# Separate buffers for modulation-weight rows and a reordered first mixer in a two-block transformer kernel

### What does this kernel compute?

```python
mod_x = silu(c) @ mod_w[layer] + mod_b[layer]          # 1024 x 6144, two layers
mod_c = silu(c_ctx) @ mod_w[layer] + mod_b[layer]
hx, hc = x * (1 + scm_x) + shm_x, ctx * (1 + scm_c) + shm_c
mix_c, mix_x = even_mixer(hc, hx, ...)                 # layer 0: gated linear attention + differential attention
#   low-rank gate: z = (h @ w_in[:, 1536:1568]) @ w_gate2 + b_gate
x = layer_norm(ALPHA * x + gm_x * mix_x)
x = layer_norm(ALPHA * x + gf_x * swiglu(x * (1 + scf_x) + shf_x))
# the second model: mod = silu(c_2) @ w_ada + b_ada    # 1024 x 9216
```

### What was edited?

- Rows leave the RW ring. Three slots of their own (MW) serve them; the first 16 have 16 places, 13 of them in tiles that are not in use yet. SyncE fetches a later row when the row three before it has been used.
- SyncE issues four rows, x, eight rows, one weight panel and four rows, in this order; the context tokens follow later. ScalarE issues the 19 small vector loads.
- CS holds 32 columns instead of 2, so a row's sums fill all 128 partitions and one copy brings them to rowb.
- The narrow gate product (32 columns of weights) is done in plain fp32 in four partition groups, its weights in a place of their own; gate1 adds the four with a four times repeated second matrix. It comes after q instead of before.
- In the first mixer, the g products go from the state steps to the gate steps; the gate steps of VectorE are cut into three; the lambda load of the second mixer comes two steps later.
- Weight prefetch counts panels alone; GpSimd and the others hold back panel splits in the state steps (calm). The scratch for dynamic transfers is 1024 bytes.

```diff
+class Rows:
+    DEEP, FIRST = 3, 16
+    def place(self, n):
+        if self.DEEP <= n < 14:
+            return self.k.A[:, 7168 + 1024 * (n - 3):8192 + 1024 * (n - 3)]
+        if 14 <= n < self.FIRST:
+            return self.k.TM[:, 1024 * (n - 14):1024 * (n - 13)]
+        return self.k.MW[:, n % self.DEEP, :]
...
+    def fetch(self, y, at):
+        while self.FIRST <= y.done_row < len(self.src):
+            n = y.done_row
+            was = n - self.DEEP if n >= self.FIRST + self.DEEP else n % self.DEEP
+            if self.step[was] >= at:
+                return
+            y.wait_ge("pe.row", was)
+            y.done_row += 1
+            y.dma(self.place(n), self.src[n]).then_inc(self.event(n), n, by=16)
...
+            k.rows.first(y, 4)
+            self.tokens(y, "x", 1024, 4)
+            k.rows.first(y, 12)
+            k.w.fetch(y, 1)
+            k.rows.first(y, 16)
...
-            num, raw = k.w.whole(p, w[kk * 128:kk * 128 + 128, c * 1024:c * 1024 + 1024].rearrange(
-                "(k p) n -> p k n", k=1), 1024)
+            raw = k.rows.place(i)
+            p.wait_ge(k.rows.event(i), i)
             p.wait_ge("s.cs", x)
             for j in range(4):
-                last = p.mm(k.banks.of("mod", b)[32 * j:32 * j + 2, 0:256], k.CS[:, x, kk, :],
+                last = p.mm(k.banks.of("mod", b)[32 * j:32 * j + 32, 0:256], k.CS[:, x, kk, :],
                             raw[:, 256 * j:256 * j + 256], kk == 0, kk == 7)
...
-            for j in range(4):
-                r = slice(32 * j, 32 * j + 2)
-                last = s.copy(k.rowb[r, :], k.banks.of("mod", b)[r, 0:256])
-            last.then_inc("s.row", b).frees("mod", b)
+            s.copy(k.rowb[:, :], k.banks.of("mod", b)[:, 0:256]).then_inc("s.row", b).frees("mod", b)
...
-            lin(p, k, Product(("gla", "r"), [wp(w, 1536, 32)], hs, 8, cover(NT), ht_ready(k, "mix0"), 32))
+            for half in range(2):
+                for kk in range(8):
+                    q = kk % 4
+                    ready(p, c0, c1, kk)
+                    last = p.mm(pv[32 * q:32 * q + 32, c0:c1], self.W1[:, kk, :], hs[half][:, kk, c0:c1].bitcast(F),
+                                half == 0 and kk < 4, half == 1 and kk > 3)
...
-        out = self.one("state 0", "g 1")
-        for x in range(1, 11):
+        out = []
+        for x in range(11):
             out += self.one(f"state {x}") + (mod if x % 2 else [])
...
+    order = start[0:2] + [("mod", 16)] * 4 + start[2:10] + [("mod", 16)] * 12 + [(pro, "late")] + gla[0].first() + [("mod_end", 16)]
+    order += lift[0:2] + early[0] + start[10:14] + lift[2:] + early[1] + [("mark", "gla.start")] + gla[0].one("r 0", "r 1")
...
+            k.rows.fetch(y, i)
             k.w.fetch(y, k.w.upto(i, 4))
```

More of the change, by code:

```diff
@@ L78, in __init__ @@
         self.who, self.real, self.k, self.book, self.seen, self.event = who, real, k, k.book, {}, None
-        self.done_hi = self.done_lo = self.done_in = 0
+        self.done_hi = self.done_lo = self.done_in = self.done_row = 0
     def wait_ge(self, name, *key):
@@ L217, in __init__ @@
     def __init__(self, k):
[L218 to L229, removed]
+        self.k, self.specs, self.asked, self.used, self.through = k, [], 0, {}, []
+        self.counting, self.left, self.calm, self.begin = False, {}, {}, (0, 0, 0)
     def panel(self, p, nk, *cuts):
@@ L247, in upto @@
         n = self.through[i]
+        if i < self.begin[0 if ahead == 4 else 1]:
+            ahead = 0
+        elif i < self.begin[2]:
+            ahead = min(ahead, 1)
         while n < len(self.specs) and n < self.through[i] + 4 and ahead and self.left.get(n - 4, -1) < i - (
                 self.calm.get(i, 0) if ahead < 4 else 0):
-            ahead -= n not in self.plain
+            ahead -= 1
             n += 1
@@ L273, in split_hi @@
             s.done_hi += 1
-            if n in self.plain:
-                continue
             nk, width, _ = self.specs[n]
@@ L286, in split_lo @@
             e.done_lo += 1
-            if n in self.plain or self.lo_name(n) != f"w.lo_{e.who}":
+            if self.lo_name(n) != f"w.lo_{e.who}":
                 continue
@@ L293, in split_lo, with __init__, event, first @@
                  ALU.subtract).then_inc(self.lo_name(n), n)
+class Rows:
+    DEEP, FIRST = 3, 16
+    def __init__(self, k):
+        self.k, self.src, self.step = k, [], {}
+    def place(self, n):
[4 more added lines that the diff above has]
+        return self.k.MW[:, n % self.DEEP, :]
+    def event(self, n):
+        return f"mw.at{n}" if self.DEEP <= n < self.FIRST else f"mw.in{n % self.DEEP}"
+    def first(self, y, upto):
+        while y.done_row < upto:
+            n = y.done_row
[3 more added lines that the diff above has]
+        while self.FIRST <= y.done_row < len(self.src):
+            n = y.done_row
+            was = n - self.DEEP if n >= self.FIRST + self.DEEP else n % self.DEEP
+            if self.step[was] >= at:
+                return
+            y.wait_ge("pe.row", was)
+            y.done_row += 1
+            y.dma(self.place(n), self.src[n]).then_inc(self.event(n), n, by=16)
 def wp(w, c0, n, r0=0, nk=8):
@@ L428, in steps, with tokens @@
     def steps(self):
-        return [(self, "vec")] + [(self, "x", i) for i in range(8)] + [(self, "ctx", i) for i in range(8)]
+        return [(self, "cc"), (self, "vec")] + [(self, "x", i) for i in range(8)] + [(self, "ctx", i) for i in range(4)]
     def sync(self, y, step, *a):
         k = self.k
-        if step == "vec":
+        if step == "cc":
             y.dma(k.CC[:, :, :], k.con["base"].rearrange("p (c n) -> p c n", c=4)).then_inc("in.cc", 0, by=16)
[L435 to L440, removed]
+            k.rows.first(y, 4)
[3 more added lines that the diff above has]
+            k.rows.first(y, 16)
+        elif step == "late":
+            self.tokens(y, "ctx", 5120, 2)
+    def tokens(self, y, name, at, n):
+        y.dma(self.k.A[:, at:at + n * D].rearrange("p (i c) -> p i c", c=D),
+              self.k.a[name].rearrange("o (i p) c -> p (o i) c", p=128)).then_inc(f"in.{name}", 0, by=16)
     def tensor(self, p, step, *a):
@@ L450, in tensor @@
             last.then_inc("pe.tr", "vec")
+        if step not in ("x", "ctx"):
             return
@@ L456, in tensor @@
         p.wait_ge(f"in.{step}", 0)
-        for x in range(n):
-            last = p.tr(pv[:, x * 128:(x + 1) * 128], stage[:, x, i * 128:(i + 1) * 128])
+        for x in range(4):
+            m = i if step == "x" else 2 * i + x // 2
+            last = p.tr(pv[:, x * 128:(x + 1) * 128], stage[:, x % n, m * 128:(m + 1) * 128])
         last.then_inc("pe.tr", "tok", step, i)
@@ L464, in vector @@
             v.ms(k.A[:, 0:640], 0.0).then_inc("v.zero", 0)
-            v.ms(k.rowb[:, :], 0.0).then_inc("v.rowb", 0)
+            v.ms(k.CS[:, :, :, :], 0.0).then_inc("v.cs", 0)
             v.ms(k.ones[:, :], 1.0)
@@ L476, in scalar @@
         if step == "vec":
+            s.wait_ge("v.zero", 0)
+            for dst, src in self.items:
+                s.dma(dst, src).then_inc("in.vec", 0, by=16)
             s.wait_ge("v.vec", 0)
+            s.wait_ge("v.cs", 0)
             for x in range(2):
@@ L480, in scalar @@
                 s.act(k.CS[:, x, :, 1], k.vec(("c_ctx", "c_ctx2")[x], 0, 8), ACT.Silu).then_inc("s.cs", x)
+        if step not in ("x", "ctx"):
             return
         i, = a
-        c0, c1, _, _ = X if step == "x" else C
         s.wait_ge("pe.tr", "tok", step, i)
-        s.act(k.XT[:, i, c0:c1], k.banks.of("tok", step, i)[:, 0:c1 - c0], ACT.Copy, scale=ALPHA).then_inc(
-            "s.tok", step, i).frees("tok", step, i)
+        if step == "x":
+            s.act(k.XT[:, i, 0:512], k.banks.of("tok", step, i), ACT.Copy, scale=ALPHA).then_inc(
+                "s.tok", step, i).frees("tok", step, i)
+        else:
+            s.act(k.XT[:, 2 * i:2 * i + 2, 512:768], k.banks.of("tok", step, i).rearrange("p (m t) -> p m t", m=2),
+                  ACT.Copy, scale=ALPHA).then_inc("s.tok", step, i).frees("tok", step, i)
 class Mod(Stage):
@@ L500, in __init__ @@
         self.at, self.turned = 0, 0
+        k.rows.src = [w[128 * kk:128 * kk + 128, 1024 * c:1024 * c + 1024] for w, _, c, _, _, _ in self.todo for kk in range(8)]
     def some(self, n, upto=168):
@@ L524, in tensor @@
                 k.banks.take(p, 1, "mod", b)
-            num, raw = k.w.whole(p, w[kk * 128:kk * 128 + 128, c * 1024:c * 1024 + 1024].rearrange(
-                "(k p) n -> p k n", k=1), 1024)
+            raw = k.rows.place(i)
+            p.wait_ge(k.rows.event(i), i)
             p.wait_ge("s.cs", x)
             for j in range(4):
-                last = p.mm(k.banks.of("mod", b)[32 * j:32 * j + 2, 0:256], k.CS[:, x, kk, :],
+                last = p.mm(k.banks.of("mod", b)[32 * j:32 * j + 32, 0:256], k.CS[:, x, kk, :],
                             raw[:, 256 * j:256 * j + 256], kk == 0, kk == 7)
             last.then_inc("pe.row", i)
```

(96 more changed lines are left out.)

### Where does the old version spend its time?

The page is one execution under the profiler, slowest core; times in us unless marked ns, Lnnn a source line. Parts: engine busy times, 40 slices in busy tenths (PEclk is TensorE's granted clock), DMA queues, the critical chain, the costliest instruction groups (busy, mean ns, idle before and its releaser), DMA issues.

```text
span 4225.5 us, 52680 instructions
## 1 busy us (share of the span) xinstructions
PE 3843.5 (91%) x22131; PEld 3215.7 (76%) x22131; DVE 1603.6 (38%) x2684; ACT 1462.9 (35%) x2381; POOL 1187.2 (28%) x748
## 2 busy tenths in 40 slices
PE   6989877999998899998899989999978879898999
PEld 4867655888887788786778878888867766687888
DVE  3344453111125656655322321011347844322113
ACT  4232343312125424434432442221345526443223
POOL 2010003121213425335323421121333423243224
PEclk8989988999999999999899989999889989898999
DMA  4221123333333121112333422222322111143333
GB/s 147 70 81 36 48 73 112 95 96 96 92 93 98 33 60 43 39 50 99 102 112 108 120 80 63 63 65 63 94 83 65 56 42 36 41 135 96 99 95 110
DMA packets 471781, 336.56 MB, mean 80 GB/s; under 512 B 17513, under 2 KB 445435, under 8 KB 471547
## 3 DMA queue, kind: packets, MB, share of 16 engines
q1 hardware_dynamic: 471547, 333.21, 26.6%
HBM read 331.07 MB, written 2.10 MB: 79 GB/s over the span
## 4 chain that ended last, share of the span: by engine, by line
PE 77%; DVE 7%; POOL 4%; ACT 4%; DMA 4%; issue 2%; SPq 0%; POOLq 0%; DVEq 0%; ACTq 0%
PE PS L107 76%; PE PS L115 2%; DVE A L124 2%; POOL RWr L124 2%; POOL TM L124 2%; ACT RWH L121 1%; DVE A L132 1%; DMA RW<-in_ffn_w_in 1%; DMA RW<-in_mod_w 1%; POOL A L124 1%; ACT A L118 1%; ACT L118 1%; DVE SM L144 0%; DVE RWr L124 0%; DMA RW<-in_ffn_w_out 0%
## 5 line engine op out<-in xcount | busy, mean ns | idle before, releaser
L124 POOL TENSOR_TENSOR RWr<-RW,RWH 128x1024 fp32r<-128x1024 f32 (+3 forms) x319 | 733.7, 2302 | 2397.9 <-ACT RWH L121 2397.8
L107 PE MATMUL PS<-HTH,RWH 128*128 128x512 f32 (+3 forms) x3376 | 1219.5, 361 | 67.4 <-POOL RWr L124 26.5
L107 PE MATMUL PS<-HTr,RWH 128*128 128x512 f32 (+3 forms) x3376 | 1191.1, 353 | 0.0
L107 PE MATMUL PS<-HTH,RWr 128*128 128x512 f32 (+3 forms) x3376 | 1189.5, 352 | 0.0
L107 PE MATMUL PS<-Ar,RWH 128*128 128x512 f32 (+1 forms) x3264 | 833.8, 346 | 28.3 <-POOL RWr L124 19.2
L107 PEld LDWEIGHTS PS<-HTH,RWH 128*128 128x128 f32 (+2 forms) x3376 | 649.9, 192 | 191.4 <-issue 78.2
L107 PEld LDWEIGHTS PS<-HTH,RWr 128*128 128x128 f32 (+2 forms) x3376 | 648.2, 192 | 87.3 <-issue 1.3
L107 PEld LDWEIGHTS PS<-HTr,RWH 128*128 128x128 f32 (+2 forms) x3376 | 650.2, 193 | 82.8 <-issue 2.9
L121 ACT ACTIVATE RWH<-RW 128x1024 fp32r<-128x1024 f32 (+3 forms) x475 | 476.4, 1006 | 624.7 <-DMA RW<-in_ffn_w_in 267.2
L107 PEld LDWEIGHTS PS<-Ar,RWH 128*128 128x128 f32 x3264 | 575.6, 195 | 121.2 <-POOL RWr L124 25.4
L107 PE MATMUL PS<-Ar,RWr 128*128 128x512 f32 (+1 forms) x1632 | 559.7, 343 | 0.0
(11 more groups left out here) (185 smaller groups left out, 3778.1 us busy)
## 6 DMA issues: line engine op xcount, KB each, us to landing
RW<-in_ffn_w_in SPq DMA_DIRECT2D x176, 512.0 KB, 3.9
RW<-in_mod_w SPq DMA_DIRECT2D x96, 512.0 KB, 4.2
RW<-in_w_ada SPq DMA_DIRECT2D x72, 512.0 KB, 3.7
RW<-in_ffn_w_out SPq DMA_DIRECT2D x64, 512.0 KB, 3.7
RW<-in_ffn_w_out SPq DMA_DIRECT2D x64, 384.0 KB, 3.3
RW<-in_mix_w_in SPq DMA_DIRECT2D x41, 512.0 KB, 3.9
RW<-in_ssd_w_in SPq DMA_DIRECT2D x40, 512.0 KB, 3.9
RW<-in_ev_w_in SPq DMA_DIRECT2D x24, 512.0 KB, 4.7
```

What stands on the lines that cost most here:

```text
L107: return self._ins(self.real and self.real.matmul(o, l, r, start=start, stop=stop, skip_group_check=True))
L124: return self._ins(self.real and self.real.tensor_tensor(out=o, in0=i0, in1=i1, op=op))
```

### How fast was the old version?

| what | value |
| --- | --- |
| median of 3 executions | 4230.46 us (4223.64 to 4238.1) |
| profiled execution | 4227.27 us, span 4225.5 us |
| TensorE busy, mean granted clock | 3843.5 us (91%), 0.943 |
| VectorE, ScalarE, GpSimd busy | 1603.6, 1462.9, 1187.2 us |
| transfers | 336.56 MB, mean 80 GB/s |
| chain that ended last | PE 77%, DVE 7%, POOL 4%, ACT 4%, DMA 4%, issue 2% |

### What was expected?

TensorE was taken as busy for 91% of the span, so only its idle stretches could shrink. Terms 11 + 8 + 16 + 20 + 12 + 5 = 72 us gave 4158 us, taken as 4164 for reappearing waits, between 4120 and 4200.

### What happened to the run time?

Change in run time: -2.5%.

The changed kernel takes 4125.43 us (median of four executions, 4113.56 to 4128.64). Its ratio to the kernel before is 0.9746, 95% interval 0.972 to 0.9772, which is 107 us of 4230 (0.0254 x 4230). The profiled execution has a span of 4126.8 us.

What follows compares the result with a forecast made beforehand.

Steps and rivals of the forecast that it cites:

- Panels no longer displaced: Weight panels that rows no longer displace: the 47.4 us of TensorE's waits for GpSimd's remainders shrink by some 12 us.
- Waits for the rows' own transfers: TensorE's 39.8 us of waits for rows, about 14 in stretches counted elsewhere: 20 us of the remaining 26 go.
- Own slots in the two state stretches of the first mixer: First mixer's two state stretches: own slots and earlier panels take away about 8 us in each, 16 in all.
- The start: Kernel start: with 16 places nothing waits for a slot, so modulation begins near 42 us instead of 52.94, 11 us earlier.
- q beside the modulation and a shorter narrow product: Modulation at the start: q runs beside it in the narrow product's place, and that product is shorter; 8 us.
- One copy instead of four: Copies to rowb: one in place of four at each of 21 groups of rows gives perhaps 5 us.
- Some of the gain reappears as waits on GpSimd or VectorE: Whole kernel: part of the summed gain returns as such waits, so 4164 us is taken instead of 4158.
- The way to slower: SyncE's wait for used rows delays panels, the 47.4 us double, most start gain is lost: about 4250 us; slower 0.04.

### Why was the prediction right, and where its steps missed?

The forecast was 4164 us, between 4120 and 4200, and faster with a chance of 0.9. The time is 4125.43 us (ratio 0.9746, 0.972 to 0.9772): inside the range, 39 us below the likeliest case. The main cause of the gain is that the modulation-weight rows (512 KB each, used as they come) left the ring of four slots that they shared with the weight panels (which must be rounded and get a remainder before TensorE can use them): with the later rows put back into the ring the kernel took 4185.15 us (ratio 0.9897, 0.9873 to 0.9921), 64 of 107 us, and the old kernel with three own slots for the rows, and of the rest of the change only the smaller scratch for transfers, gained 52 us (ratio 0.9876, 0.9855 to 0.9897). Whether a shared ring with three more slots would do the same was not tried. The forecast named this mechanism as one of six terms and gave it 12 us.

That the time fell into the range owes something to luck. Three terms of 44 us in all (20, 16 and 8) brought little, and what made up for them was one term far too small and one part of the change that was not in the sum. In what follows a group is eight rows, whose sums two transposes turn into columns; a group's time is that of its transposes.

- **Panels no longer displaced, put at 12 us: the step that was mis-sized.** The forecast took it for a side effect. TensorE's waits for panel remainders, of GpSimd and VectorE together, fell from 60.1 us to 14.4 us, and came back to 61.9 us with the rows in the ring. The forecast had counted only GpSimd's 47.4 us and a quarter of that. The pattern was in the old trace: right before the first feed-forward stage of the second model the chain went from a cluster of rows to the transfer of a panel (7.25 us), its rounding (1.06 us) and its remainder (2.35 us), and TensorE was idle for 9.3 us.
- **Waits for the rows' own transfers, 20 of 26 us to be won: wrong.** In the whole span they went from 39.8 to 34.8 us; from the fourth group of rows on, from 26.2 to 23.9 us. A cluster still asks for six to eight rows of 512 KB at once, and three slots hold three. With own slots alone these waits even rose, to 49.4 us, while the kernel became faster. A wait named after rows was taken for the price of the rows, but the dear part of their place in the ring was charged to the panel behind them.
- **Own slots in the two state stretches of the first mixer, put at 16 us: wrong.** The first of them lies between the second and the third group. Own slots made that stretch longer in both comparisons: 165.1 us with them alone against 159.1 us before, and 161.3 us in the changed kernel against 155.5 us with the later rows in the ring. TensorE waits there for the rows themselves (5.3 us in the changed kernel, 2.9 us before). The second lies between the third and the fourth group and took 136.5 us before, 125.6 us in the changed kernel. There the new order of the mixer won it: with the old order the stretch took 141.1 us, and with own slots alone 139.0 us, but 120.3 us with the new order and the rows in the ring. Own slots show no gain there. Nor is 125.6 against 120.3 us a loss that they are shown to cause: the changed kernel with three places for the first rows, whose program is the same in this stretch, took 119.9 us.
- **The start, put at 11 us: right mechanism, too small.** Modulation began at 35.99 us instead of 52.94 us, 17 us earlier. The sum went by 298 GB/s, a mean over 20 us with waits for slots in it and not the most that the transfers reached: from 25 to 35 us the old trace has 346 GB/s. With 16 places the transfers ran at 367 GB/s from the start until the second group was turned. With three places the two groups took 51.60 us at 236 GB/s, and modulation began at 52.73 us.
- **q beside the modulation and a shorter narrow product, put at 8 us: too much.** From the second to the third group of rows, a stretch that also holds the first state stretch, the kernel takes 161.3 us where it took 159.1 us. With the later rows in the ring it took 155.5 us, so all of the change but the own slots won 3.6 us there. The modulation phase, up to the first gate product, grew from 18.6 us (52.94 to 71.51) to 23.1 us (35.99 to 59.08), and only 24 of q's 48 matmuls ran in it. It is as long with the later rows in the ring (22.9 us), so own slots for these have no part in that. The context tokens are now transposed and scaled inside this phase, and ScalarE rounds two panels there ahead of them (44.55 and 46.06 us). Which of these lengthened it was not tried.
- **One copy instead of four, put at 5 us: of that order.** TensorE's waits for rowb, the target of these copies, fell from 14.0 to 4.9 us. With own slots alone, and four copies, they were 10.9 us. The copy was not tried apart.
- **The mixer's new order was not in the sum.** With the order of before, and panel splits no longer held back in the state steps, the kernel took 4147.62 us (ratio 0.9808, 0.9785 to 0.9832), 26 us more. Three kinds of waits that the new order takes away (7.3 us for VectorE's gate products, 3.4 us at the second mixer's start, three of 3.5 us for ScalarE's copies of v) make 21.3 us in the trace. The largest gain of one stretch, 35.2 us in the one that holds the second mixer (407.2 to 372.0 us), is of both kinds: with the later rows in the ring it took 395.8 us, with the old order 388.2 us.
- **Some of the gain reappears as waits on GpSimd or VectorE, put at 6 us: not seen.** Apart from remainders, TensorE's waits for GpSimd add up to 71.6 us before and 71.1 us after, those for VectorE to 106.9 and 86.8 us. TensorE's busy time fell as well: for the same 1980 matmuls of the stretch that holds the second mixer, from 341.3 to 327.5 us, while its idle time fell from 65.9 to 44.5 us and the mean granted clock, between the levels of 1.2 and 2.4 GHz, rose from 0.89 to 0.94. The Trainium skill ("TensorE: Matmul & The Clock Gate", Part 1) says that the lower level is the default and that activity releases it; the trace agrees in direction with these numbers.
- **The way to slower, SyncE's wait for a used row ahead of the panels, at about 4250 us:** with own slots alone the old kernel was 20.8 us behind at the fifth group of rows (602.9 against 582.1 us), 9.6 us of it from the first group. The panel waits did not double, and the later stretches won more. Whether SyncE's waits had a part in the loss was not tried apart.

One part of the change delayed the vectors. ScalarE issued its small vector loads from 1.56 us, as SyncE had, but TensorE could use the vectors only at 16.47 us instead of 9.59 us. The last of these loads took 7.40 us from its issue, where in the old kernel TensorE went on 1.4 us after the issue. The likely reason is that four rows and x were issued in the same microseconds; it was not tried apart. The Trainium skill ("DMA: Bandwidth & Descriptors", Issuing engines are not separate DMA queues) says that transfers issued by different engines run on the same 16 DMA engines and interleave; the trace agrees, with that wait of 16.5 us and the DMA engines 98% busy up to 35.1 us. No cost of it shows: TensorE took up the rows that had arrived, and the last transfer it waited for before the second group was turned was that of the last row (0.7 us, at 33.89 us).

The single effects (64 us for putting the later rows back, 26 us for the old order, and 14 us for giving the first rows three places instead of 16: 4137.27 us, ratio 0.9779, 0.9739 to 0.9819) add up to 104 of 107 us. The last of them has intervals that overlap with those of the full change, and rests on the trace of the start; of the 16.5 us lost there the profiled execution was only 2.7 us behind at its end. That the effects add up this closely is not a proof that they are independent: own slots were worth 64 us with the rest of the change and 52 us without it.

### What carries over to other kernels?

When two kinds of transfers share a ring, look for what the one that comes in clusters does to the other: here the cost stood in the trace as a wait for the second kind's preparation, right behind the first kind's cluster. Follow the transfer, the split and the wait of that place along the chain, and do not go by the wait that bears the first kind's name. A rate read while the consumer was freeing slots one by one was a lower bound here, and should not be used for a stretch in which all transfers can be issued at once. And before a few microseconds of one stretch are put down to a change, compare two traces of the same program there: here they differed by 5.7 us (119.9 and 125.6 us), with the granted clock.

### What did the runs show of the hardware?

With 16 places the transfers ran at 367 GB/s over the first 35.1 us, with the DMA engines 98% busy. While slots were freed one by one they ran at 298 GB/s over 20 us of the old kernel (20 to 40 us; 346 GB/s from 25 to 35 us), and at 236 GB/s over 51.6 us with three places. The eight matmul records of one row, fp32 with 256 columns into four groups of partitions, took 0.61 us together at full clock (the kernel before, at 131.50 us), where a single record shows 0.38 us: the records of the groups overlap. Just before, eight fp32 records of 256 columns with 64 rows of weights took 1.13 us (at 130.43 us).
